# Two unused strips in SBUF ahead of the split operands of the feed-forward products

## The edit

Two tensors that no instruction reads or writes are declared. `inner_shift` takes 32 float32 (128 bytes) ahead of `inner_hi`, `x1_shift` takes 96 float32 (384 bytes) ahead of `x1_hi`. What follows each inside its own `with` block moves by that much: `inner_hi`, `inner_lo`, `gate_rows`, `hidden`, `fg` by 128 bytes, and `x1_hi`, `x1_lo`, `down_raw_b`, `val_rows`, `inner` by 384 bytes. All else stays, as the blocks end before the next tensors outside are laid out. No instruction, wait or order is added, removed or moved.

```diff
@@ -139,6 +139,7 @@
         rstd2_col = sb(ctx, "rstd2_col", [P, 1])
         fin = sb(ctx, "fin", [P, 6])
         with ExitStack() as ffn:
+            sb(ffn, "inner_shift", [P, 32])
             inner_hi = sb(ffn, "inner_hi", [P, 2, GRP, P], F32R)
             inner_lo = sb(ffn, "inner_lo", [P, 2, GRP, P], F32R)
             gate_rows = sb(ffn, "gate_rows", [P, GRP, EXT])
@@ -203,6 +204,7 @@
         with ExitStack() as w:
             x1T = sb(w, "x1T", [P, KT, EXT])
             x1g = sb(w, "x1g", [P, KT, EXT])
+            sb(w, "x1_shift", [P, 96])
             x1_hi = sb(w, "x1_hi", [P, KT, P], F32R)
             x1_lo = sb(w, "x1_lo", [P, KT, P], F32R)
             down_raw_b = sb(w, "down_raw_b", [P, 2, D])
```

## The computation

```python
h = rmsnorm(x, norm1_g[l])
proj = h @ w_in[l]                      # 1024 x 2304: conv a and gate, pool, q, k, v
...                                     # conv module, pooling mixer, stick-breaking attention
mix = jnp.concatenate([y_conv, y_pool, y_attn], axis=-1)
x = x + mix @ w_out[l]
h2 = rmsnorm(x, norm2_g[l])
val, gate = jnp.split(h2 @ ffn_up[l], 2, axis=-1)      # 2816 columns each
gate = jax.nn.gelu(causal_dwconv(gate, ffn_dw_w[l], ffn_dw_b[l]), approximate=False)
x = x + (val * gate) @ ffn_down[l]      # 2816 x 1024
...
return rmsnorm(x, final_g)
```

## The kernel as it stood

| tensor | start | start modulo 512 |
|---|---|---|
| `x_hi`, `x_lo` | 49952, 82720 | 288 |
| `w_hi`, `w_lo` | 115488, 131872 | 288 |
| `val_hi`, `val_lo` | 82720, 99104 | 288 |
| `down_hi`, `down_lo` | 115488, 131872 | 288 |
| `x1_hi`, `x1_lo` | 197536, 201632 | 416 |
| `inner_hi`, `inner_lo` | 28832, 32928 | 160 |
| `down_raw_a`, `down_raw_b` | 181024, 205728 | 288, 416 |
| `gate_w`, `x1g` | 49952, 193376 | 288, 352 |

### One profiled run, no edit

One profiled execution on the slowest core, in us unless ns is written; L12 is line 12 of the kernel. 1 busy time (PEld: TensorE's weight loads), 2 busy tenths in 40 slices (PEclk: granted clock), 3 DMA queues, 4 the chain that ended last, 5 costly groups with the idle time before them and its releaser, 6 DMA issues.

```text
span 269.8 us, 4207 instructions; the slowest of 8 cores (267.2 to 269.8 us)
## 1 busy us (share of the span) xinstructions
PE 260.5 (97%) x1658; PEld 226.4 (84%) x1658; DVE 184.2 (68%) x318; ACT 141.2 (52%) x224; POOL 28.0 (10%) x44
## 2 busy tenths in 40 slices
PE   7799999999999999999999999999999999999991
PEld 6688888899977877878889999889888988999880
DVE  1766333696799999975300559497886896877863
ACT  3866482825015758637720752482665347644733
POOL 1105200547080000000000030000000000000000
PEclk9999999999999999999999999999999999999997
DMA  5999999959311414209999499808999999991002
GB/s 136 324 238 309 283 319 319 339 139 364 82 60 47 136 71 155 80 4 293 304 333 364 115 271 338 307 18 304 293 339 319 304 339 350 334 330 49 2 0 78
DMA packets 19043, 59.29 MB, mean 220 GB/s; under 512 B 2000, under 2 KB 4432, under 8 KB 18384
## 3 DMA queue, kind: packets, MB, share of 16 engines
q1 hardware_dynamic: 18736, 58.75, 67.8%
q10 hardware_dynamic: 288, 0.27, 0.3%
HBM read 58.49 MB, written 0.52 MB: 219 GB/s over the span
## 4 chain that ended last, share of the span: by engine, by line
PE 95%; DMA 2%; ACT 1%; issue 0%; DVE 0%; SPq 0%; DVEq 0%; ACTq 0%
PE psum L564 39%; PE psum L570 16%; PE psum L804 15%; PE psum L634 7%; PE psum L773 6%; PE psum L692 3%; PE psum L733 3%; DMA x_raw<-in_xT 2%; PE psum L666 2%; PE psum L833 1%; PE psum L678 1%; PE psum L715 0%; PE psum L602 0%; PE psum L700 0%; PE psum L869 0%; PE psum L669 0%
## 5 line engine op out<-in xcount | busy, mean ns | idle before, releaser
L1292 DVE TENSOR_TENSOR val_lo<-val_raw,val_hi 128x1024 fp32r<-128x1024 f32 (+1 forms) x24 | 26.0, 1132 | 25.7 <-ACT val_hi L1057 25.7
L804 PE MATMUL psum<-x1g,gate_w 128*128 128x130 f32 x352 | 41.3, 275 | 0.0
L804 PEld LDWEIGHTS psum<-x1g,gate_w 128*128 128x128 f32 x352 | 40.6, 191 | 0.5
L570 PE MATMUL psum<-x_hi,w_hi 128*128 128x512 f32 x64 | 24.6, 391 | 2.5 <-ACT x_hi L908 2.5
L564 PE MATMUL psum<-w_hi,x_hi 128*128 128x512 f32 x64 | 26.1, 408 | 0.0
L564 PE MATMUL psum<-w_hi,x_lo 128*128 128x512 f32 x64 | 25.1, 392 | 0.0
L564 PE MATMUL psum<-w_lo,x_hi 128*128 128x512 f32 x64 | 25.0, 390 | 0.0
L570 PE MATMUL psum<-x_lo,w_hi 128*128 128x512 f32 x64 | 24.9, 389 | 0.0
L570 PE MATMUL psum<-x_hi,w_lo 128*128 128x512 f32 x64 | 24.9, 389 | 0.0
L1057 ACT ACTIVATE val_hi<-val_raw 128x1024 fp32r<-128x1024 f32 (+1 forms) x24 | 21.6, 976 | 0.0
L1266 DVE TENSOR_TENSOR_SCAN keep<-keep 128x1024 f32<-128x1024 f32 (+1 forms) x9 | 20.3, 2254 | 0.0
(11 more groups left out here) (174 smaller groups left out, 509.2 us busy)
## 6 DMA issues: line engine op xcount, KB each, us to landing
gate_w<-in_gate_w SPq DMA_DIRECT2D x22, 512.0 KB, 9.9
val_raw<-in_val_w SPq DMA_DIRECT2D x5, 2048.0 KB, 14.2
own_w<-in_own_w SPq DMA_DIRECT2D x10, 512.0 KB, 14.3
down_raw_a<-in_down_w SPq DMA_DIRECT2D x10, 512.0 KB, 5.5
down_raw_b<-in_down_w SPq DMA_DIRECT2D x10, 512.0 KB, 6.8
x_raw<-in_xT SPq DMA_DIRECT2D x16, 256.0 KB, 7.4
wk_raw<-in_wk SPq DMA_DIRECT2D x8, 256.0 KB, 7.7
xn_a<-in_xn SPq DMA_DIRECT2D x4, 512.0 KB, 7.7
```

What stands on the lines that cost most here:

```text
L570: return mm(bank[PAIRS * h + c].rearrange("p (t n) -> p t n", n=P), (w_hi, w_lo)[a][:, k, c * P:(c + 1) * P], (x_hi, x_lo)[b][:, HT * h:HT ...
L804: ins = mm(bank[4 + m % 2][:, i * 256:i * 256 + EXT], gate_w[:, (f + i) % TT, k, :], x1g[:, k, :], start=(k == 0 and i == 0), stop=(k == K ...
L1292: tt(val_lo[:, k, 0:n], val_raw[:, g % 2, k, 0:n], val_hi[:, k, 0:n].bitcast(F32), ALU.subtract).then_inc(s["val_low"], 1)
```

## Timing with the edit

About level: a run takes 0.4% less time than it did.

| what | before | changed |
|---|---|---|
| median of 20 runs each | 272.04 us | 270.83 us |
| ratio, with its 95% interval | | 0.996 (0.994 to 0.9979) |
| first gate product to last matmul, core 3 | 105.00 us | 103.88 us |

The changed kernel is faster by 1.2 us, 0.4%: its interval lies clear of 1, but the change is under the 1% that a single measurement of this kernel tells apart. The ratios leave out executions in which some cores ran at a much lower granted clock and the time was some 20 us longer or more, as in one of the 20 before.

What follows compares the result with a forecast made beforehand. The prediction took TensorE to bound the kernel, busy 260.5 of 269.8 us. Gains of 0.84 + 0.08 + 0.12 + 0.12 = 1.16 us off 271.97 gave 270.8 us, with an 8-in-10 range of 269.8 to 272.1 us.

Steps and rivals of the forecast that it cites:

- 1. eight pieces of 24: val(0) to val(4), down(0) to down(2): each falls from a mean of 5.585 us to 5.48, 0.84 us in all.
- 2. last 18 of `down(3)`: The 18 matmuls of down(3) after the gate pair that cuts it: 4.20 us falls to 4.12, gaining 0.08 us.
- 3. the piece of 36: 24 matmuls of 256 columns gain 0.06 us (between 0 and 0.12), 12 of 512 columns gain 0.06 us.
- 4. the last 24: The last 24 matmuls, right after transposes, fall from 5.60 to 5.48 us, gaining 0.12 us.
- The mechanism: In val and down, stationary and moving operands at equal places modulo 512 shorten a step by 5.4 to 6.3 ns.
- The rival of no effect: The place modulo 512 does nothing; val and down steps are longer for another reason; time 272.0 us; chance 0.19.
- Equality modulo 512 looks sufficient: In keys and values the short step does not follow the operands' distance through many multiples of 512 bytes.
- The rival of a longer step: Equal places in val and down settle in a longer step, costing 1.6 us, 273.5 us; chance 0.04.
- The covers: Slack before waits: 0.33 us left ahead of the fifth down group, 9 us for the last two down tiles' transfers.
- the rival of a new wait: VectorE or the transfers pace the groups, so matmuls start later by what they save; 272.0 us; chance 0.03.
- Two of the signs: On the changed kernel's profile: TensorE busy about 259.3 us, and the span falling by 0.4 to 1.7 us.

Runs made afterwards that it cites:

- values_apart: Against the kernel before: 128-byte strip ahead of w_hi gives keys and values unequal places, 64-float32 x1_shift and inner_shift give val and down equal ones; ratio 1.0031 (0.9985 to 1.0076).
- x1_only: Against the kernel before: only x1_shift (96 float32) added, the inner product stays at 160 modulo 512; ratio 0.9952 (0.991 to 0.9994).
- inner_only: Against the kernel before: only inner_shift (32 float32) added; no ratio to be had, first gate product to last matmul 104.38 us against 105.00.
- gate_rows_1024: Against the changed kernel: x1g gets rows of 1,024 bytes in place of 520 and starts at 288 modulo 512; ratio to before 0.9956 (0.9933 to 0.9978).

## Review

### Why the prediction was right, and where it was not

Taken from core 3, the steps of the sum against what they measured:

| step of the prediction | predicted gain | measured |
|---|---|---|
| 1. eight pieces of 24 | 0.84 us | 44.69 - 43.77 = 0.92 us |
| 2. last 18 of `down(3)` | 0.08 | 4.20 - 4.13 = 0.07 |
| 3. the piece of 36 | 0.12 | 5.63 - 5.62 = 0.01 |
| 4. the last 24 | 0.12 | 5.60 - 5.50 = 0.10 |
| sum | 1.16 | 1.10 (the whole stretch: 105.00 - 103.88 = 1.12) |

The predicted time, 270.8 us, and the measured 270.83 agree better than the steps do, and to 0.03 us that is luck: the forecast started from a median of three, the twenty times of the changed kernel spread from 269.73 to 273.01 us, and the errors of steps 1 and 3 partly cancel. The 1.12 us of the chain is the firmer number.

- *The mechanism* held: a short step in both stages once the places are equal, at an unchanged clock, with keys, values and gate pairs as before. `values_apart` and the single strips show it as cause and not as company.
- *The rival of no effect* fell. The Trainium skill ("SBUF — State Buffer", "SBUF: two separate sides") has the rule that TensorE never waits for anyone. As far as other engines go, the windows agree with it; the forecast of no gain that the prediction drew from it does not hold, as the step depends on where TensorE's own two operands lie, by 5.0 to 6.6 ns in these two kernels. That their reads meet is a guess that no run here tests.
- *Step 3 was mis-sized.* I took the 24 matmuls of 256 columns to gain 0.06 us, half of what their wide neighbours suggest, with nothing as the lower bound. They lose. In the changed kernel 22 steps take (253.95 - 251.33) / 22 = 119.1 ns each, the last 14 of them a constant (253.95 - 252.27) / 14 = 120 ns:

```profile
251.33 0.28 PE L566 MATMUL psum<-val_lo,x_hi 128*128 128x256 f32 x1
...
252.27 0.28 PE L566 MATMUL psum<-val_hi,x_hi 128*128 128x256 f32 x1
...
253.95 0.28 PE L566 MATMUL psum<-val_hi,x_lo 128*128 128x256 f32 x1
```

  Before, the same 22 steps took (255.22 - 252.61) / 22 = 118.6 ns each:

```profile
252.61 0.28 PE L564 MATMUL psum<-val_lo,x_hi 128*128 128x256 f32 x1
...
255.22 0.28 PE L564 MATMUL psum<-val_hi,x_lo 128*128 128x256 f32 x1
```

  Some 0.02 us the wrong way where 0.06 of gain was forecast, and at the 12 wide ones of the same piece a gain of 0.04 us (2.56 to 2.52), also under its 0.06. `x1_only` and `inner_only` show the two apart: 5.64 and 5.58 us against 5.63. A bound of zero with no reason against a loss was no bound.
- *"Equality modulo 512 looks sufficient"* was true and only half the rule: equality modulo 256 is enough. Nothing in the trace of before could show it, as no product there has a distance of 256.
- *The rival of a longer step* fell as well: equal places gave 226.7 ns in every kernel that had them, and the longest of all settled steps, 234.3, belongs to an unequal one.
- *The covers* held, and so fell the rival of a new wait: no wait of TensorE from 159 us on, and VectorE, whose tensors moved too, is busy 184.3 us against 184.2.
- *Two of the signs did not show on the page.* TensorE's busy time should have been about 259.3 us and was 261.5, and the span, which had to fall by 0.4 to 1.7 us, rose from 269.8 to 270.1, both because of the clock dip in the keys of core 7. On core 3, the core of the earlier trace rows, the span fell to 268.4 us, by 1.4. A number of the whole span was a poor sign for a change of 0.4%; the pieces of the chain, and the weight loads, still 188 to 189 ns, were signs that held.

### What to carry to other kernels

When two runs of the same matmuls differ by a few per cent at the same clock with every neighbour ruled out, compare the addresses of their stationary and moving operands. For split products of 512 columns back to back, put both at the same place modulo 256 bytes: it costs an unused strip and gave about 2% of the time of those matmuls (44.69 to 43.77 us), here 0.4% of the kernel. Check narrower matmuls on their own, and judge a change of this size by pieces of the chain on a core whose clock held, not by a span.

### What the runs showed of the hardware that I had not expected

- The mean step of back-to-back split matmuls depends on the distance of their operands modulo 256 bytes, not smoothly: 226.7 ns at 0 and 256, 228.9 at 448, 231.7 to 234.3 at 32, 64, 96, 128, 384, 416 and 480.
- After an interruption it takes up to ten steps to settle in `val` and `down`, thirteen at the start of the keys of before, even at equal places. In `gate_rows_1024` a piece of 24 that settled at once took 5.44 us against 5.49 in the changed kernel.
- At 256 columns the order turns: 120.0 ns at distances 0 and 256, 117.2 to 118.8 at 32, 64, 96, 128 and 448, 116.7 at 480, the best seen (last 12 steps). What makes the steps settle where they do stays open; the runs show where, not why.
